# Two attentions, one network: the weight split of 24 chunks by casting and adding transfers in place of VectorE's subtraction

## The chip, the core and the metric

One Trainium2 chip, one core. The metric is the device time of one execution in microseconds, as the median of several runs; a profile of one further execution shows what every engine did in it. The engines are TensorE (matmuls, PE), VectorE (DVE), ScalarE (ACT), GpSimd (POOL) and SyncE (SP, which here only issues transfers).

## The reference

Two blocks over 512 tokens of width 1024, everything in float32. The parts that matter here are two of many projections:

```python
def dilated_layer(...):                       # first block, second layer
    qz = h @ w_in                             # 1024 x 4096: 24 query heads of 128, and z
    q = rms_norm(q, q_norm_g) * (HEAD_DIM ** -0.5)
    ...                                       # attention of 8 heads in each of three groups, dilation 1, 4, 16
    o = jnp.sum(alpha[..., None] * jnp.stack(outs), axis=0)
    y = o.reshape(bsz, s, B_WIDTH) * jax.nn.silu(z)
    return x + gate * (y @ w_out)

def hybrid_mixer(...):                        # second block
    proj = u @ w_in                           # queries, keys, values, convolution input, gates g
    y_a = chunked_attention(q, k, v, rel_table) @ w_attn_out
    y_b = conv_module(c_in, ...)
    gates = jax.nn.sigmoid(g + gate_bias)
    merged = gates[..., :D_MODEL] * y_a + gates[..., D_MODEL:] * y_b
    return merged @ w_out
```

Before them stand a gated MLP and the shared keys and values, around them two feed-forward layers.

## The kernel before

**Split products.** TensorE multiplies in a float32 format of fewer bits (fp32r). So each operand is a sum of a high part (the value rounded to that format) and a low part (what is left, rounded again), and each product is three matmuls: high x high, low x high, high x low. A weight chunk is 128 x 2048 floats, 1 MB. It goes through four steps in one of two slots (chunk number modulo 2) of the tiles raw, w_high and w_low:

1. SyncE loads it into raw with two transfers of 0.5 MB (`put`, L464 for a pair of columns, L455 of others). It first waits for w_ready, that is, until the chunk two before it in the same slot has been split.
2. ScalarE copies raw to w_high, which rounds (`high_part`, L1326). It waits for the load and, through tile_ready, until TensorE has used the chunk two before.
3. VectorE writes w_low = raw - w_high (`low_part`, L1830) and counts up w_ready. For the first two chunks of phase bo GpSimd does it (L675).
4. TensorE waits for w_ready (`chunk`) and uses both parts.

**Order.** There is no scheduler: each engine has its program written out by hand, and semaphores join them. A step stands in an engine's program where the author put it, and whatever stands behind it waits too.

**The qz stage** (phase qz, 16 chunks, some 510 to 773 us, and then bo). Each chunk gives two tiles of 512 tokens (`tile_half`, L891 to L893, 24 matmuls a tile); four tiles, two chunks, are one head: the queries of its three groups and its z. Between the halves of each tile TensorE does a part of the attention of the head before: scores (L909, L915), transposes of the probabilities (L929, L934), in the second slot the weighted sums (L956, L963), in the fourth the sums of the squares of the queries (L433). VectorE makes the score rows (L2181, L2166), maxima (L2192) and the scaling (L2207); ScalarE the exponentials (L1528) and all evacuations (L1512, L1513, L1517). ScalarE's high part of the next chunk stands behind the evacuation of the first tile of a chunk, VectorE's low part at the beginning of the slot after that.

**The gates stage** (phase gates, 8 chunks, some 1317 to 1452 us) is built the same way round the 32 rows of the second attention (`gate_half`, L1247 to L1249; softmax2 and scale2 on VectorE, L2489 to L2505). VectorE also does the steps of the convolution there (L2443) and its norm. ScalarE's high part stands four rows apart, early in each chunk, VectorE's low part one row behind it. At its end GpSimd adds four tiles (`tile_sum`).

## Time and profile before

| what | value |
|---|---|
| three runs | 1919.34, 1919.51, 1920.83 us; median 1919.51 |
| the profiled execution | 1920.68 us, its span 1919.0 us |
| TensorE matmuls | 1829.7 us busy (95%), 8618 of them |
| TensorE weight loads | 1493.1 us (78%) |
| VectorE | 1047.5 us (55%) |
| ScalarE | 736.6 us (38%) |
| GpSimd | 52.7 us (3%) |
| low parts on VectorE (L1830) | 149, 337.1 us, 2263 ns each |
| high parts on ScalarE (L1326) | 151, 284.6 us, 1885 ns each |
| TensorE's granted clock, mean | 0.989 |

A matmul of 512 columns shows 0.39 us but one starts every 0.23 us, since they are pipelined. So 95% does not mean that TensorE is at its limit all the time; the chain that ended last and the idle times of single stages tell more. The number in square brackets behind a row of a timeline is the idle time of that engine just before it and what ended it.

### The profile page before, as it was taken

The page shows a single profiled execution, that of the slowest core. Times are in us where ns is not written, and L with a number is a line of the kernel's source. Part 1 is how long each engine was busy: PE and PEld are TensorE (multiplying, and loading weights), DVE is VectorE, ACT ScalarE, POOL GpSimd, SP SyncE. Part 2 cuts the span into 40 slices and gives each one's busy share as a digit, 9 for nine tenths or more (in the row PEclk, how much of TensorE's full clock was granted, in tenths as well). Part 3 has the DMA queues.
Part 4 walks back from the last instruction along what each step waited for, and adds up shares of the span by engine and source line. Part 5 has one row for each costly group of instructions (what it writes and reads, how often), then busy time and mean ns, then how long its engine had stood idle before and what let it go on. Part 6 is the DMA issues. An engine that isn't in the chain of part 4 may idle for free.

```text
span 1919.0 us, 22232 instructions
## 1 busy us (share of the span) xinstructions
PE 1829.7 (95%) x8618; PEld 1493.1 (78%) x8618; DVE 1047.5 (55%) x1498; ACT 736.6 (38%) x1008; POOL 52.7 (3%) x103
## 2 busy tenths in 40 slices
PE   4999999989999999999999999999999999999998
PEld 3788888856877777778888887987667888888887
DVE  6336666458566667654444314699876453333223
ACT  4445554224355555432322214323453342223212
POOL 1000001000000000100000000000000000000000
PEclk8999999989999999999999999999999999999999
DMA  8346565521322212233333232232223323342321
GB/s 331 134 131 190 175 176 173 152 77 66 88 66 66 66 50 62 66 94 104 88 111 97 101 108 88 78 120 66 66 66 105 93 76 100 88 120 77 121 88 66
DMA packets 246679, 201.10 MB, mean 105 GB/s; under 512 B 6386, under 2 KB 225860, under 8 KB 245572
## 3 DMA queue, kind: packets, MB, share of 16 engines
q1 hardware_dynamic: 238048, 166.25, 29.3%
q0 software_dynamic: 8064, 33.56, 5.0%
q8 instruction: 55, 0.90, 0.2%
q14 instruction: 28, 0.23, 0.0%
q10 hardware_dynamic: 484, 0.16, 0.0%
HBM read 197.83 MB, written 2.11 MB: 104 GB/s over the span
## 4 chain that ended last, share of the span: by engine, by line
PE 77%; DVE 13%; ACT 5%; issue 3%; DMA 1%; DVEq 0%; SPq 0%; POOL 0%; ACTq 0%; POOLq 0%
PE acc L700 13%; PE acc L701 13%; PE acc L702 13%; PE sc L1066 6%; DVE s_s_row L2166 4%; PE acc L1066 3%; DVE s_w_low L1830 2%; PE tr L1066 2%; ACT s_w_high L1326 2%; PE ob L1066 2%; PE misc L1066 2%; PE sc L701 1%; PE sc L702 1%; DMA s_ada_w<-in_a_ada_w 1%; PE sc L700 1%
## 5 line engine op out<-in xcount | busy, mean ns | idle before, releaser
L1830 DVE TENSOR_TENSOR s_w_low<-s_raw,s_w_high 128x2048 fp32r<-128x2048 f32 (+1 forms) x149 | 337.1, 2263 | 356.2 <-ACT s_w_high L1326 356.1
L1326 ACT ACTIVATE s_w_high<-s_raw 128x2048 fp32r<-128x2048 f32 x151 | 284.6, 1885 | 205.0 <-PE acc L1066 167.7
L700 PE MATMUL acc<-s_h_high,s_w_high 128*128 128x512 f32 x880 | 345.1, 392 | 1.6 <-DVE s_sg L2402 1.6
L701 PE MATMUL acc<-s_h_low,s_w_high 128*128 128x512 f32 x880 | 342.5, 389 | 0.0
L702 PE MATMUL acc<-s_h_high,s_w_low 128*128 128x512 f32 x880 | 342.5, 389 | 0.0
L700 PEld LDWEIGHTS acc<-s_h_high,s_w_high 128*128 128x128 f32 x880 | 165.3, 188 | 37.6 <-issue 4.0
L702 PEld LDWEIGHTS acc<-s_h_high,s_w_low 128*128 128x128 f32 x880 | 165.2, 188 | 34.2
L701 PEld LDWEIGHTS acc<-s_h_low,s_w_high 128*128 128x128 f32 x880 | 165.3, 188 | 33.7 <-issue 0.2
L1702 ACT ACTIVATE s_hid_high<-s_hd 128x512 fp32r<-128x512 f32 x44 | 27.8, 632 | 219.3 <-DVE s_hd L2411 119.0
L891 PE MATMUL acc<-s_h_high,s_w_high 128*128 128x512 f32 x256 | 107.6, 420 | 2.2 <-DVE s_w_low L1830 1.4
L700 PE MATMUL acc<-s_b_high,s_w_high 128*128 128x512 f32 x224 | 91.5, 409 | 11.7 <-DVE s_b_low L1879 7.7
L893 PE MATMUL acc<-s_h_high,s_w_low 128*128 128x512 f32 x256 | 101.0, 394 | 0.0
L892 PE MATMUL acc<-s_h_low,s_w_high 128*128 128x512 f32 x256 | 100.6, 393 | 0.0
L701 PE MATMUL acc<-s_b_low,s_w_high 128*128 128x512 f32 x224 | 88.7, 396 | 0.0
L702 PE MATMUL acc<-s_b_high,s_w_low 128*128 128x512 f32 x224 | 88.6, 396 | 0.0
L2443 DVE SCALAR_TENSOR_TENSOR s_cy<-s_glu,s_cols,s_cy 128x512 f32<-128x512 f32 x120 | 81.1, 744 | 0.0
L2166 DVE SCALAR_TENSOR_TENSOR s_s_row<-sc,s_tiny,s_bias 32x128 f32<-32x128 f32 (+3 forms) x256 | 76.0, 297 | 4.0
L700 PEld LDWEIGHTS acc<-s_b_high,s_w_high 128*128 128x128 f32 x224 | 42.8, 191 | 26.1 <-issue 13.1
L2404 DVE TENSOR_TENSOR s_hd<-s_rstd,acc 128x512 f32<-128x512 f32 x22 | 15.1, 687 | 87.9 <-PE acc L702 87.9
L891 PEld LDWEIGHTS acc<-s_h_high,s_w_high 128*128 128x128 f32 x256 | 48.6, 190 | 13.1 <-DVE s_w_low L1830 2.1
L893 PEld LDWEIGHTS acc<-s_h_high,s_w_low 128*128 128x128 f32 x256 | 48.3, 189 | 11.0
L892 PEld LDWEIGHTS acc<-s_h_low,s_w_high 128*128 128x128 f32 x256 | 48.7, 190 | 9.0
(460 smaller groups left out, 3354.4 us busy)
## 6 DMA issues: line engine op xcount, KB each, us to landing
s_raw<-in_a_w_in SPq DMA_DIRECT2D x48, 512.0 KB, 5.0
s_raw<-in_ffn_w_gate SPq DMA_DIRECT2D x44, 512.0 KB, 4.0
s_raw<-in_ffn_w_up SPq DMA_DIRECT2D x44, 512.0 KB, 5.2
s_raw<-in_ffn_w_down SPq DMA_DIRECT2D x40, 512.0 KB, 4.1
s_raw<-in_w_in SPq DMA_DIRECT2D x36, 512.0 KB, 4.4
s_raw<-in_b_w_in SPq DMA_DIRECT2D x32, 512.0 KB, 4.8
s_ada_w<-in_b_ada_w POOLq DMA_DIRECT2D x24, 512.0 KB, 5.0
s_ada_w<-in_a_ada_w POOLq DMA_DIRECT2D x8, 1024.0 KB, 12.4
```

Source lines behind the costliest of these rows:

```text
L700: pe.matmul(bank[b][:, :], w_high[:, o:o + P], hi, start=(k == 0), stop=False, skip_group_check=grouped)
L701: pe.matmul(bank[b][:, :], w_high[:, o:o + P], lo, start=False, stop=False, skip_group_check=grouped)
L702: mm = pe.matmul(bank[b][:, :], w_low[:, o:o + P], hi, start=False, stop=(k == nk - 1), skip_group_check=grouped)
L891: pe.matmul(acc[b][:, :], w_high[:, o:o + P], hi, start=(k == 0), stop=False, skip_group_check=True)
L892: pe.matmul(acc[b][:, :], w_high[:, o:o + P], lo, start=False, stop=False, skip_group_check=True)
L893: mm = pe.matmul(acc[b][:, :], w_low[:, o:o + P], hi, start=False, stop=(k == KD - 1), skip_group_check=True)
L1066: mm = pe.matmul(row_bank[t][h][:, :], lhs, rhs[:, o + h * T:o + (h + 1) * T], start=(k == n == 0), stop=(ends and n == 2), skip_group_che ...
L1326: act.activation(w_high[:, part], raw[:, part], ACT.Copy).then_inc(w_high_ready, 1)
L1702: act.activation(hid_high[n][:, :], hd[b][:, :], ACT.Copy).then_inc(hid_high_ready, 1)
L1830: dve.tensor_tensor(w_low[:, w], raw[:, w], w_high[:, w].bitcast(F32), ALU.subtract).then_inc(w_ready, 1)
L2166: ins = dve.scalar_tensor_tensor(out=row[t * QUAD:(t + 1) * QUAD, w0 + (g - 1) * w:w0 + g * w], in0=sc[g][own_rows, t * P:t * P + w], scal ...
L2443: dve.scalar_tensor_tensor(out=cy_n, in0=glu[:, i + n * GW:i + n * GW + T], scalar=col("conv_dw_w_2", i * CT + n), in1=cy_n, op0=ALU.mult, ...
```

## The change

For 24 chunks, qz 1 to 15, the first two of bo and gates 1 to 7, the split is made in another way:

- GpSimd issues a **casting transfer** raw to w_high when the slot is free (it waits for the load and for tile_ready).
- ScalarE, at the place where it made the high part, writes the **negated high part** of raw to w_low (`negated`: the same copy with scale -1 and the same rounding).
- GpSimd, behind ScalarE's semaphore low_negated, issues an **adding transfer** of raw onto w_low: w_low = raw - high.
- TensorE (`chunk`) and SyncE (`wait_slot`) wait for the landings of both, high_cast and low_added, in place of w_ready. The counts of w_ready and w_high_ready for the other chunks are corrected (`by_engines`, `moved`), and two of SyncE's loops are written out.
- VectorE's 22 low parts and GpSimd's two are gone. GpSimd's tile_sum stands ahead of the transfers of gates 4.

```diff
+BY_QUEUE = [C0["qz"] + j for j in range(1, 16)] + [C0["bo"], C0["bo"] + 1] + [C0["gates"] + g for g in range(1, 8)]
+def by_engines(c):
+    return c + 1 - sum(m <= c for m in BY_QUEUE)
+def slot_use(c):
+    return sum(m <= c and m % 2 == c % 2 for m in BY_QUEUE)
...
 def wait_slot(q, s):
...
+                if isinstance(q, int) and before in BY_QUEUE:
+                    sp.wait_ge(high_cast[s], 16 * slot_use(before))
+                    sp.wait_ge(low_added[s], 16 * slot_use(before))
...
-            for s in range(2):
-                pool.wait_ge(w_high_ready, C0["bo"] + s + 1)
-                w = slice(s * SLOT, (s + 1) * SLOT)
-                pool.tensor_tensor(w_low[:, w], raw[:, w], w_high[:, w].bitcast(F32), ALU.subtract).then_inc(w_ready, 1)
+            def by_queue(c, tiles):
+                s = c % 2
+                w = slice(s * SLOT, (s + 1) * SLOT)
+                pool.wait_ge(w_landed[s], 32 * (c // 2) + 32)
+                pool.wait_ge(tile_ready, tiles)
+                pool.dma_start(w_high[:, w], raw[:, w]).then_inc(high_cast[s], 16)
+                pool.wait_ge(low_negated, BY_QUEUE.index(c) + 1)
+                pool.dma_start(w_low[:, w], raw[:, w], accum_op=ALU.add).then_inc(low_added[s], 16)
+            for j in range(1, 16):
+                by_queue(C0["qz"] + j, T0["qz"] + 2 * (j - 1))
             for s in range(2):
+                by_queue(C0["bo"] + s, TILES_END["qz"] - 2 * (1 - s))
...
-            tile_sum()
+            for g in range(1, 8):
+                if g == 4:
+                    tile_sum()
+                by_queue(C0["gates"] + g, T0["gates"] + 2 * (g - 1))
...
             def chunk(c):
-                pe.wait_ge(w_ready, c + 1)
+                if isinstance(c, int) and c in BY_QUEUE:
+                    pe.wait_ge(high_cast[c % 2], 16 * slot_use(c))
+                    pe.wait_ge(low_added[c % 2], 16 * slot_use(c))
...
+            def negated(c, tiles):
+                s = c % 2
+                w = slice(s * SLOT, (s + 1) * SLOT)
+                act.wait_ge(w_landed[s], 32 * (c // 2) + 32)
+                act.wait_ge(tile_ready, tiles)
+                act.activation(w_low[:, w], raw[:, w], ACT.Copy, scale=-1.0).then_inc(low_negated, 1)
...
                     if t is not None and t % 2 == 0 and t < 4 * NQ - 2:
-                        next_high(q0 + t // 4, t // 2 % 2, t0 + t)
+                        negated(C0["qz"] + t // 2 + 1, t0 + t)
...
-                    if low is not None:
-                        next_low(*low)
-                        low = None
...
-                if n % 4 == 1:
+                if n == H2 * TT - 3:
                     next_low(q0 + n // 8, n // 4 % 2)
```

VectorE in the qz stage, in the first slots of a head (s_yf is the product of the attention's output and z, s_s_row a score row). Before:

```order
L2206 RECIPROCAL s_tiny<-s_tiny 128x1 [waits p_ready]
L2207 TENSOR_SCALAR s_s_row_132<-s_s_row_132,s_tiny 128x512 [waits dve_own]
L1830 TENSOR_TENSOR s_w_low<-s_raw,s_w_high 128x2048 [waits w_high_ready]
L2218 TENSOR_TENSOR s_yf_124<-ob,s_zb_142 128x512 [waits h_ready,pv_ready,h_high_ready,evac1]
L2181 SCALAR_TENSOR_TENSOR s_s_row_133<-sc,s_tiny,s_bias 128x256 [waits p_turned,scores_ready]
```

and in the changed kernel:

```order
L2274 RECIPROCAL s_tiny<-s_tiny 128x1 [waits p_ready]
L2275 TENSOR_SCALAR s_s_row_132<-s_s_row_132,s_tiny 128x512 [waits dve_own]
L2286 TENSOR_TENSOR s_yf_125<-ob,s_zb_143 128x512 [waits h_ready,pv_ready,h_high_ready,evac1]
L2249 SCALAR_TENSOR_TENSOR s_s_row_133<-sc,s_tiny,s_bias 128x256 [waits p_turned,scores_ready]
L2234 SCALAR_TENSOR_TENSOR s_s_row_133<-sc,s_tiny,s_bias 32x96 x8
```

The subtraction and its wait for ScalarE are gone from between the scaling and the product; nothing else changed places.

GpSimd from the end of the first block's set-up on. Before:

```order
L668 AFFINE_SELECT s_dist<-s_dist 128x128 [waits pool_own]
L668 AFFINE_SELECT s_dist<-s_dist 128x128 [waits dist_thinned]
L675 TENSOR_TENSOR s_w_low<-s_raw,s_w_high 128x2048 [waits w_high_ready] x2
L682 TENSOR_TENSOR s_ln_220<-s_cy 128x512 [waits conv_step]
L682 TENSOR_TENSOR s_ln_221<-s_cy 128x512
```

and in the changed kernel, where the first pairs of 17 stand behind the set-up:

```order
L697 AFFINE_SELECT s_dist<-s_dist 128x128 [waits pool_own]
L697 AFFINE_SELECT s_dist<-s_dist 128x128 [waits dist_thinned]
L707 DMA s_w_high<-s_raw 128x2048 [waits tile_ready,w_landed1]
L709 DMA s_w_low<-s_raw 128x2048 [waits low_negated]
L707 DMA s_w_high<-s_raw 128x2048 [waits tile_ready,w_landed0]
L709 DMA s_w_low<-s_raw 128x2048 [waits low_negated]
```

GpSimd's queue is now a casting and an adding transfer in turn, each behind a wait of its own.

## Rows read from the trace of the kernel before

**Rows 1.** Chain that ended last, by line, 560 to 735 us (qz stage).

```profile
by line: DVE s_s_row L2166 27.5%; issue 17.2%; ACT s_w_high L1326 11.4%; DVE s_w_low L1830 8.0%; DVE s_tiny L2192 6.4%; DVE s_s_row L2181 5.1%; ACT L1517 3.7%; ACT s_s_row L1528 3.0%; ACT s_bias L1471 2.8%; ACT s_q_squares L1513 2.8%; ACT s
```

**Rows 2.** Timeline of TensorE, one head: start, duration, line, tiles, [idle before].

```profile
597.56 0.50 PE L891 MATMUL acc<-s_h_high,s_w_high 128*128 128x512 f32 x1
...
601.36 0.70 PE L909 MATMUL sc<-s_kT,s_qT 128*128 128x256 f32 x2 [0.77 <-DVE s_tiny L2238]
...
616.39 0.48 PE L891 MATMUL acc<-s_h_high,s_w_high 128*128 128x512 f32 x1
...
627.16 0.85 PE L433 MATMUL ob<-s_q_squares,s_ones 128*32 128x384 f32 x8 [1.27 <-ACT s_q_squares L1513]
...
631.46 0.49 PE L891 MATMUL acc<-s_h_high,s_w_high 128*128 128x512 f32 x1
```

**Rows 3.** Timeline of ScalarE in the same head.

```profile
609.53 0.72 ACT L1528 ACTIVATE s_s_row<-s_s_row,s_tiny 128x512 f32<-128x512 f32 x1 [0.88 <-DVE s_tiny L2193]
...
611.20 1.91 ACT L1326 ACTIVATE s_w_high<-s_raw 128x2048 fp32r<-128x2048 f32 x1
...
625.34 0.62 ACT L1528 ACTIVATE s_s_row<-s_s_row,s_tiny 128x384 f32<-128x384 f32 x1 [2.09 <-DVE s_tiny L2193]
...
627.17 1.91 ACT L1326 ACTIVATE s_w_high<-s_raw 128x2048 fp32r<-128x2048 f32 x1
```

**Rows 4.** Timeline of VectorE, its subtractions around the same head.

```profile
595.22 2.29 DVE L1830 TENSOR_TENSOR s_w_low<-s_raw,s_w_high 128x2048 fp32r<-128x2048 f32 x1 [2.41 <-ACT s_w_high L1326]
...
613.14 2.29 DVE L1830 TENSOR_TENSOR s_w_low<-s_raw,s_w_high 128x2048 fp32r<-128x2048 f32 x1 [2.08 <-ACT s_w_high L1326]
```

**Rows 5.** Timelines, opening of qz: ScalarE's high parts, TensorE's first matmuls of chunks 1 to 3.

```profile
516.38 1.92 ACT L1326 ACTIVATE s_w_high<-s_raw 128x2048 fp32r<-128x2048 f32 x1
...
520.68 0.50 PE L891 MATMUL acc<-s_h_high,s_w_high 128*128 128x512 f32 x1
...
527.42 1.92 ACT L1326 ACTIVATE s_w_high<-s_raw 128x2048 fp32r<-128x2048 f32 x1
...
532.70 0.39 PE L891 MATMUL acc<-s_h_high,s_w_high 128*128 128x512 f32 x1
...
544.01 1.91 ACT L1326 ACTIVATE s_w_high<-s_raw 128x2048 fp32r<-128x2048 f32 x1
...
548.30 0.50 PE L891 MATMUL acc<-s_h_high,s_w_high 128*128 128x512 f32 x1 [1.39 <-DVE s_w_low L1830]
```

**Rows 6.** Transfers: issues 235 to 300 us (last: us to landing); GpSimd's queue, 330 to 392.

```profile
s_ada_w<-in_b_ada_w POOLq DMA_DIRECT2D x11, 512.0 KB, 3.9
...
q0 software_dynamic: 860, 3.14, 14.1%
```

**Rows 7.** TensorE after a gap; two stretches (engines' busy us, PEclk, DMA share, GB/s).

```profile
469.24 0.62 PE L700 MATMUL acc<-s_b_high,s_w_high 128*128 128x512 f32 x1 [3.43 <-ACT s_k_sq L1452]
...
469.20:472.80 3.60, 3.56 (x9) 2.85 (x10) 3.56 (x4) 0.46 (x1) 0.00 (x0) 0.53 0.00 0
...
593.30:600.40 7.10, 7.10 (x38) 5.17 (x38) 5.02 (x12) 4.94 (x6) 0.00 (x0) 1.00 0.19 54
```

**Rows 8.** Timeline of VectorE, the scaling of 448 columns, without and under GpSimd's subtraction.

```profile
755.76 0.45 DVE L2207 TENSOR_SCALAR s_s_row<-s_s_row,s_tiny 128x448 f32<-128x448 f32 x1
...
781.70 2.16 DVE L2207 TENSOR_SCALAR s_s_row<-s_s_row,s_tiny 128x448 f32<-128x448 f32 x1
```

**Rows 9.** Gates: chain by line 1316 to 1353; waits 1316 to 1452; timelines of one chunk.

```profile
by line: DVE s_cy L2443 32.6%; DVE s_w_low L1830 11.9%; DVE s_tiny L2496 9.9%; DVE s_s_row L2505 7.1%; issue 6.6%; DVE s_s_row L2489 6.0%; PE acc L1247 4.1%; DVE s_s_row L2492 3.6%; DVE s_v L2471 3.5%; DVE s_tiny L2497 2.9%; PE acc L1249 2.
...
PEld misc L1218 <- DVE s_s_row L2505: 8.5, 6, 2.2
...
1369.10 0.49 PE L1247 MATMUL acc<-s_h_high,s_w_high 128*128 128x512 f32 x1
...
1373.23 1.92 ACT L1326 ACTIVATE s_w_high<-s_raw 128x2048 fp32r<-128x2048 f32 x1
...
1385.89 0.50 PE L1247 MATMUL acc<-s_h_high,s_w_high 128*128 128x512 f32 x1
```

More of the change, by code:

```diff
@@ L330, in build @@
         w_high_ready, w_ready = sem("w_high_ready"), sem("w_ready")
+        high_cast = [sem("high_cast0"), sem("high_cast1")]
+        low_negated, low_added = sem("low_negated"), [sem("low_added0"), sem("low_added1")]
         tile_ready = sem("tile_ready")
@@ L449, in _ @@
         def _(sp):
+            moved = 0
             def wait_slot(q, s):
-                if not isinstance(q, int) or q > 0:
-                    sp.wait_ge(x_landed, 16 * TT)
-                    sp.wait_ge(w_ready, 2 * q + s - 1)
+                before = 2 * q + s - 2
+                if isinstance(q, int) and q == 0:
+                    return
+                sp.wait_ge(x_landed, 16 * TT)
+                if isinstance(q, int) and before in BY_QUEUE:
+                    sp.wait_ge(high_cast[s], 16 * slot_use(before))
+                    sp.wait_ge(low_added[s], 16 * slot_use(before))
+                elif isinstance(q, int):
+                    sp.wait_ge(w_ready, by_engines(before))
+                else:
+                    sp.wait_ge(w_ready, 2 * q + (s - 1 - moved))
             def column(n0):
@@ L550, in _ @@
             q0 = C0["bo"] // 2
-            with sp.Fori(0, 2) as i:
+            for i in range(2):
                 for s in range(2):
                     chunk_wide(i + q0, s, W["b_out"], i * 512 + s * 2 * P)
+            moved = MOVED_QZ
             def ffn(l, post, pre=None):
@@ L583, in _ @@
             q0 = C0["gates"] // 2
-            with sp.Fori(0, 4) as i:
+            for i in range(4):
                 for s in range(2):
@@ L587, in _ @@
                     chunk_paired(i + q0, s, W["in2"], n0, W["in2"], n0 + D)
+            moved = MOVED_GATES
             q0 = C0["outs"] // 2
@@ L707, in product @@
                         between(k)
+            moved = 0
             def chunk(c):
-                pe.wait_ge(w_ready, c + 1)
+                if isinstance(c, int) and c in BY_QUEUE:
+                    pe.wait_ge(high_cast[c % 2], 16 * slot_use(c))
+                    pe.wait_ge(low_added[c % 2], 16 * slot_use(c))
+                elif isinstance(c, int):
+                    pe.wait_ge(w_ready, by_engines(c))
+                else:
+                    pe.wait_ge(w_ready, c + (1 - moved))
             def sum_square(n, k):
@@ L1170, in ffn @@
                 by_rows(f"dn{l}", lambda k: hid_high[k], lambda k: hid_low[k], hid_ready, (l - 1) * FFK)
+            moved = MOVED_QZ
             ffn(1)
@@ L1312, in _ @@
             first_chunks("wo", "gu2", 6)
+            moved = MOVED_GATES
             ffn(2)
@@ L1560, in _ @@
             a = NQ - 1
-            high_part(bo_q, 0, t0 + 4 * NQ - 2)
+            negated(C0["bo"], t0 + 4 * NQ - 2)
             stores(a - 1, 3)
@@ L1564, in _ @@
             leave(4 * NQ - 1)
-            high_part(bo_q, 1, TILES_END["qz"])
+            negated(C0["bo"] + 1, TILES_END["qz"])
             row_exp(a, 1)
@@ L1795, in _ @@
                     gate(n // 2 - 1)
-                if n % 4 == 0:
+                if n == H2 * TT - 4:
                     next_high(q0 + n // 8, n // 4 % 2, t0 + n // 2)
+                elif n % 4 == 0:
+                    negated(C0["gates"] + n // 4 + 1, t0 + n // 2)
                 conv_norm(n - LN_AT)
@@ L1824, in _ @@
             own = Chain(dve, dve_own)
+            moved = 0
             def low_part(q, s):
-                dve.wait_ge(w_high_ready, 2 * q + (s + 1))
+                if isinstance(q, int):
+                    dve.wait_ge(w_high_ready, by_engines(2 * q + s))
+                else:
+                    dve.wait_ge(w_high_ready, 2 * q + (s + 1 - moved))
                 w = slice(s * SLOT, s * SLOT + chunk_width(q, s))
@@ L2248, in _ @@
                         scale(*before)
-                    if low is not None:
-                        next_low(*low)
-                        low = None
                     if n == 3:
@@ L2265, in _ @@
                         y_rest(s - 2)
-                    if t is not None and t % 2 == 0 and t < 4 * NQ - 2:
-                        low = q0 + t // 4, t // 2 % 2
             scale(a - 1, 3)
@@ L2295, in low_of_x @@
                    .then_inc(h_ready, 1)
-            dve.wait_ge(w_ready, C0["bo"] + 2)
+            dve.wait_ge(w_ready, by_engines(C0["bo"] + 1))
             for i in range(KD):
@@ L2577, in _ @@
             q0, t0 = C0["outs"] // 2, T0["outs"]
+            moved = MOVED_GATES
             for b in range(2):
```

1 line of the change is left out of this document (added).

## The prediction

> **What bounds the kernel now.** The page comes first: TensorE is the engine with the most work, so the first question is where it does not run freely. The view of the chain that ended last, taken for the middle of the attention stage of the first block (560 to 735 us), answers it for that stage: VectorE's score rows (L2166) hold 27.5%, and the two halves of the weight split, ScalarE's high part (L1326) and VectorE's low part (L1830), hold 11.4% and 8.0% [rows 1]. So it is a ring of VectorE and ScalarE that sets the pace there, not the matmuls. The timeline of TensorE tells how far it is behind: one head of the attention takes two chunks, from 597.56 to 616.39 (I call it A) and on to 631.46 (B), 18.8 and 15.1 us, 33.9 in all, and inside them TensorE stands idle only 0.77 us before the scores and 1.27 us before the sums of squares [rows 2]. TensorE's own work is thus 18.0 and 13.8 us a chunk. **That is the first thing to see:** the change frees VectorE, but however free it is, a head can shrink by 2.0 us only.
>
> The second is what stands between a chunk's high part and TensorE's first matmul on it. ScalarE's high part is not made when the slot comes free (at the start of the chunk before) but after the evacuation of a tile of that chunk. In A it runs 611.20 to 613.11, which is 15.55 us into the chunk, and TensorE needs the result at 616.39, 3.3 us later. In B it ends at 629.08, 12.7 us into the chunk, and TensorE wants it at 631.46, 2.4 us later [rows 2, 3]. VectorE's subtraction takes 2.29 us of this and just fits, though VectorE had been idle 2.08 and 2.41 us for it [rows 4]. In the opening of the stage the gaps from ScalarE's end to TensorE's start are 2.38 us (518.30 to 520.68), 3.36 (529.34 to 532.70) and 2.38 (545.92 to 548.30); the last of these starts already waits 1.39 us for the subtraction [rows 5].
>
> **Part 1, the subtraction is replaced by an adding transfer: the term that decides.** ScalarE's instruction stays where it is, with the same shape and the same source, only its target and sign differ: 1.91 us as before. After it GpSimd issues a transfer of 1 MB that reads raw and the negated high part and writes their sum, and TensorE waits for its landing. Call X the time from ScalarE's end to TensorE's start. TensorE's start of the next chunk cannot be earlier than ScalarE's end plus X, so each of the 15 chunks from qz 1 to qz 15 has a length of (ScalarE's end) + X unless TensorE's own work is longer.
>
> No row of the trace shows an adding transfer, so X has bounds. GpSimd's transfers of 0.5 MB land after 3.9 us (median of 11) and six of them take 14.1% of 16 engines in 62 us, which is 1.45 us each, so 2.9 us for 1 MB; the fixed part is 2.45 us [rows 6]. As a plain copy the adding one would take 2.45 + 2.9 = 5.35 us, with some 0.15 us for the two semaphores X = 5.5. It reads two operands for each one that it writes; if the reads set its pace, it is 2.45 + 5.8 + 0.15 = 8.4. I take 7.8, close to the upper bound because two reads are what the instruction asks for, and somewhat below since both come from on-chip memory and the 3.9 us includes a read of HBM (an estimate). The Trainium skill (Collectives: The Full Stack, section "The bandwidth ceiling: the fold count and why AG ≠ RS ≠ AR") says that a reducing transfer runs at half the speed of a copy, since two sources are read through the same ring; by that rule X is the 8.4 above, and the sum would be 9 us higher than mine.
>
> Now the relief. VectorE no longer waits for ScalarE and no longer subtracts, so its rows are 2 to 4 us earlier, and what ScalarE waited for VectorE goes: 0.88 us before 609.53 in A and 2.09 us before 625.34 in B [rows 3]; in A TensorE's own 0.77 us goes as well [rows 2]. ScalarE's negated part then ends 15.55 - 0.77 - 0.88 = 13.9 us into A and 12.7 - 2.1 = 10.6 us into B. A head becomes 13.9 + 10.6 + 2 x 7.8 = 40.1 us in place of 33.9: **6.2 us more, five times** (heads 2 to 6): +31.0. TensorE stands still 3.7 us at the end of A and 4.6 us at the end of B. In the last head only its A has such an end: 13.9 + 7.8 - 18.8 = +2.9. In the opening each start moves by X less its gap [rows 5]: 5.4 + 4.4 + 5.4, and a fourth one with B's gap and B's relief 7.8 - 2.4 - 2.1 = 3.3, together +18.5. Sum of this part: **+52.4**.
>
> **Part 2, TensorE's clock.** At 469.24 TensorE came back after 3.43 us without work, and in the following 3.6 us the granted clock was 0.53, the lower of its two levels (1.2 of 2.4 GHz) for nearly the whole stretch. In the stretch 593.3 to 600.4, after one of the 1.2 us gaps, it stayed at 1.00 [rows 7]. The new stalls of 3.7 to 5.4 us are of the first kind. The price of one is 0.47 x 3.6 = 1.7 us, and it adds in full, because the tile that ScalarE waits for comes later by as much. It is nothing where the clock holds; I take 1.7 for each of the 15: **+25.5**.
>
> **Part 3, the casting transfer.** Pool issues it when the chunk before the last is used up, at the very start of A or B, and it lands some 5.5 us later (the copy's price) where TensorE wants it after 15 us or more. It is covered by some 10 us of matmuls and costs nothing; from a duration of 15 us on it would be what TensorE waits for. Queued behind it on GpSimd is only the adding transfer of the same chunk. What it moves past on SyncE: the load of raw for a slot now waits for the adding transfer's landing, 5 us later than before, but its chunk is wanted a whole chunk later: nothing.
>
> **Part 4, the end of the stage.** GpSimd's two subtractions go. Under the second, VectorE's scaling at 781.70 took 2.16 us, against 0.45 us for its like elsewhere [rows 8], on a path where VectorE leads: -1.7. GpSimd's subtraction took longer than VectorE's, so the two bo chunks lose less than 15 others do, and I count nothing for them.
>
> **Part 5, the gates stage.** Here ScalarE's part is early: 1373.23 + 1.92 is 6.1 us into the chunk that starts at 1369.10, and the next starts at 1385.89; with X = 7.8 the sum lands 2.9 us before, so nothing is stalled there unless X is over 10. VectorE is the bound in the first 37 us: the low part holds 11.9% of the chain there, 4.4 us [rows 9]. Over the whole stage TensorE waits 8.5 us for VectorE's scaled rows at the costliest of these waits [rows 9]; I take 3.6 of that, since only some of these rows stand behind a subtraction. **-8.0**.
>
> **The sum.** 52.4 - 1.7 + 25.5 - 8.0 = +68.2 on the profiled run's own 1920.68 us (span 1919.0) gives 1988.9; that run lies 1.2 us above the median of 1919.51, so the forecast is **1988 us**.
>
> **Rivals.** (a) The adding transfer is no slower than a copy. X = 5.5 takes 2.3 us from each of 15 ends: 52.4 - 34.5 = 17.9 for part 1, stalls of 2.3 us and less in A and B that may or may not cost clock (0 to 14), so +8 to +22: 1928 to 1942. For it: the engines are idle when it starts. Against it: two reads. (b) **The other side: the fixed part is shorter on chip than from HBM, and VectorE's relief wins.** Its place is again the end of A and B. Each us of X is worth 15 us, so without clock costs the 42.7 us of parts 1, 4 and 5 are gone at X = 5.0, and from there down the kernel is faster; at X = 4.5 it is 1913 us, and if X falls to 3.2, B's slack (13.8 - 10.6), TensorE's own work is the bound, the heads give back 2.0 us each, and the time is about 1900. For it: VectorE holds so much of the chain [rows 1]. Against it: even half the bytes took 3.9 us. The Trainium skill (DMA: Bandwidth & Descriptors, section "Anatomy of one DMA") fits 2.0 us plus the bytes at 436 GB/s for such a transfer, 4.4 us here; by that X is 4.6 and the time 1914. (c) The addition is slower than two reads, or it queues with the raw load or with the next casting transfer, which is issued while it is under way as soon as TensorE stalls. At X = 12 each of 15 ends costs 4.2 us more: 2051 us, and the gates stage would begin to stall as well.
>
> **Chances.** The forecast's case, X between 5.6 and 10: 0.62. (a) and (b) together, X below 5.6: 0.22, of which 0.12 lie below 4.8 us and are faster by over 0.2%, 0.05 are within 0.2% (some 4 us, what a measurement can tell from no change) and 0.05 slower. (c): 0.16. So faster 0.12, same 0.05, slower 0.83. The range takes in (a) wholly and (b) down to X = 4.8 (1918), and (c) up to about 12 (2055).
>
> **What would show it.** Right: in the qz stage TensorE's first matmul of a chunk waits 3 to 6 us for the adding transfer's landing, ScalarE's part ends about 13.9 and 10.6 us into A and B, the landing comes 7 to 8 us after issue, the granted clock falls below 1 in most slices between 510 and 800 us, and the gates stage is some 8 us shorter. Wrong: landings of 5 us or less, a clock that stays at 1.00 in spite of the stalls (my 25.5 us), ScalarE's part still bound by VectorE, or waits for the landing in the gates stage.

## The result and the profile after

| | time, us |
|---|---|
| before, four runs on the same chip | median 1919.81, 1919.34 to 1920.83 |
| changed kernel, four runs | median 1978.28, 1976.40 to 1983.87 |
| ratio | 1.0309, 95% interval 1.0296 to 1.0321 |
| profiled execution of the changed kernel | 1976.5, its span 1974.9 |

The change makes the kernel 3.1% slower, some 58 us. The forecast was 1988 us and a range of 1918 to 2055; the median lies 10 us below the forecast and inside the range. Which steps held and which were mis-sized is told below.

The page of the changed kernel first: engines, the DMA queue that GpSimd issues on, the shares of the chain that ended last, TensorE's matmuls on the high parts in the stage, and the two new transfers (number, size, median us from issue to landing).

```profile
PE 1844.4 (93%) x8618; PEld 1506.1 (76%) x8618; DVE 995.6 (50%) x1476; ACT 737.5 (37%) x1008; POOL 77.2 (4%) x149
...
q0 software_dynamic: 14976, 83.89, 14.9%
...
PE 85%; DVE 7%; issue 4%; ACT 2%; DMA 1%; DVEq 0%; SPq 0%; POOL 0%; ACTq 0%; POOLq 0%
...
L942 PE MATMUL acc<-s_h_high,s_w_high 128*128 128x512 f32 x256 | 115.3, 450 | 63.3 <-issue 62.5
...
s_w_high<-s_raw POOLq DMA_DIRECT2D x24, 1024.0 KB, 6.9
s_w_low<-s_raw POOLq DMA_DIRECT2D x24, 1024.0 KB, 7.0
```

VectorE is relieved by 51.9 us (1047.5 to 995.6), as the change says, and the kernel is slower all the same. TensorE stood idle for 63.3 us ahead of these matmuls, where the kernel before shows 2.2 for its line (L891). The trace puts 62.5 of that down to "issue", that is, to nothing that it names, but they are the waits at the starts of the 15 chunks, and each of these starts comes 0.09 us after the landing of the chunk's adding transfer. In a run below, the same wait carries the transfer's name.

The chain that ended last, by line, over the stretch of [rows 1]:

```profile
by line: issue 21.9%; PE acc L942 20.4%; PE acc L943 18.8%; PE acc L944 18.7%; PE ob L1007 4.1%; PE sc L966 4.1%; PE sc L960 3.9%; PE ob L1014 3.5%; PE misc L985 2.0%; PE ob L451 1.8%; PE tr L980 1.8%
```

VectorE's 27.5% for the score rows is gone, and so are the two halves of the split. What is left is TensorE's own work and the waits for the landing (21.9% of "issue"). The ring of VectorE and ScalarE no longer sets the pace; a new one does: a tile's evacuation, ScalarE's negated part, the transfer, the next chunk. Its members, in the head that answers to [rows 2 to 4]: TensorE's first matmuls of four chunks with the idle time before them, and two matmuls further on.

```profile
608.61 0.47 PE L942 MATMUL acc<-s_h_high,s_w_high 128*128 128x512 f32 x1 [3.00 <-issue]
...
626.90 0.47 PE L942 MATMUL acc<-s_h_high,s_w_high 128*128 128x512 f32 x1 [4.50 <-issue]
...
627.73 0.63 PE L942 MATMUL acc<-s_h_high,s_w_high 128*128 128x512 f32 x1
...
649.48 0.47 PE L942 MATMUL acc<-s_h_high,s_w_high 128*128 128x512 f32 x1 [3.01 <-issue]
...
650.25 0.39 PE L942 MATMUL acc<-s_h_high,s_w_high 128*128 128x512 f32 x1
...
667.79 0.47 PE L942 MATMUL acc<-s_h_high,s_w_high 128*128 128x512 f32 x1 [4.50 <-issue]
```

ScalarE's negated parts in the same stretch, and GpSimd's two issues behind one of them:

```profile
617.59 1.91 ACT L1387 ACTIVATE s_w_low<-s_raw 128x2048 fp32r<-128x2048 f32 x1
...
640.17 1.91 ACT L1387 ACTIVATE s_w_low<-s_raw 128x2048 fp32r<-128x2048 f32 x1
...
658.48 1.91 ACT L1387 ACTIVATE s_w_low<-s_raw 128x2048 fp32r<-128x2048 f32 x1
```

```profile
642.38 0.88 POOL L709 DMA_DIRECT2D s_w_low<-s_raw  x1 [19.33 <-ACT s_w_low L1387]
646.58 0.55 POOL L707 DMA_DIRECT2D s_w_high<-s_raw  x1 [3.32 <-PE acc L944]
```

Chunk A runs from 626.90 to 649.48, 22.6 us, chunk B to 667.79, 18.3 us: 40.9 us a head in place of 33.9 (the mean of the five heads is 41.8). ScalarE's part ends at 642.08, GpSimd issues at 642.38, the data land 7.0 us later at 649.39, TensorE starts at 649.48. So X, the time from ScalarE's end to TensorE's start, is 7.40 us; it is 7.38 to 7.43 in eleven of the 15 ends, 7.62 in one, and 7.99 to 8.52 in three. In these three the trace shows no packet of a raw load between issue and landing, but one or two packets of 8 or 16 KB of an instruction queue on the same DMA engines, and in the twelve others none.

The clock, in two stretches of 4.3 us behind such a stall (columns as in [rows 7]):

```profile
626.90:631.20 4.30, 4.30 (x12) 3.39 (x13) 0.00 (x0) 0.71 (x3) 0.00 (x0) 0.60 1.05 314
649.40:653.70 4.30, 4.22 (x19) 3.52 (x20) 0.73 (x2) 0.73 (x2) 0.00 (x0) 1.00 1.02 307
```

Behind the stall of 4.50 us the granted clock is 0.60 in the mean, mostly the lower level, and a matmul takes 0.63 us where it takes 0.39 otherwise. Behind the stall of 3.01 us it stays at 1.00. The mean from 509 to 830 us is 0.92.

GpSimd's subtractions are gone, and the scaling that stood under the second of them [rows 8] is back at its usual length:

```profile
847.83 0.45 DVE L2275 TENSOR_SCALAR s_s_row<-s_s_row,s_tiny 128x448 f32<-128x448 f32 x1
```

In the gates stage nothing waits for a landing; two starts of chunks on TensorE, and the chain from 1379 to 1416 us, which answers to [rows 9]:

```profile
1379.85 0.50 PE L1299 MATMUL acc<-s_h_high,s_w_high 128*128 128x512 f32 x1
...
1395.77 0.50 PE L1299 MATMUL acc<-s_h_high,s_w_high 128*128 128x512 f32 x1
```

```profile
by line: DVE s_cy L2505 32.5%; DVE s_tiny L2558 10.0%; PE acc L1299 7.3%; DVE s_s_row L2567 7.1%; issue 6.5%; DVE s_s_row L2551 6.0%; PE acc L1301 5.6%; PE acc L1300 5.6%; DVE s_s_row L2554 3.6%; DVE s_v L2533 3.5%; DVE s_tiny L2559 2.9%; P
```

The low part's 11.9% is gone from it and VectorE's convolution steps hold the same share as before.

**Where the time went**, by TensorE's first matmul of a chunk (us; the last two columns are runs told below):

| stretch | before | after | matmuls in the stalls | early part |
|---|---|---|---|---|
| opening, qz chunks 0 to 3 | 54.0 | 76.4 | 71.6 | 50.5 |
| heads 2 to 6, chunks 4 to 13 | 169.5 | 209.0 | 197.5 | 156.8 |
| chunk 14, last A | 18.8 | 22.9 | 21.4 | 17.8 |
| chunk 15 to the first gates chunk | 564.7 | 562.4 | 559.3 | 559.3 |
| the eight gates chunks | 134.2 | 126.9 | 127.0 | 127.0 |

The three rows of the qz stage give +66.0 us, the others -2.3 and -7.2, and the stage begins 0.6 us earlier: +55.9, which is the difference of the spans (1974.9 and 1919.0).

### The profile page after: what moved, and what is told of

Read it like the earlier page. It is cut to its first block, busy times and chain, and to the rows that moved or that the text cites. A ratio compares the mean times of both kernels' runs of the same rounds, so it can differ in the third digit from the quotient of the medians.

```text
span 1974.9 us, 22214 instructions
## 1 busy us (share of the span) xinstructions
PE 1844.4 (93%) x8618; PEld 1506.1 (76%) x8618; DVE 995.6 (50%) x1476; ACT 737.5 (37%) x1008; POOL 77.2 (4%) x149
## 4 chain that ended last, share of the span: by engine, by line
PE 85%; DVE 7%; issue 4%; ACT 2%; DMA 1%; DVEq 0%; SPq 0%; POOL 0%; ACTq 0%; POOLq 0%
PE acc L743 12%; PE acc L744 12%; PE acc L745 12%; PE sc L1117 5%; PE acc L942 3%; PE acc L944 3%; PE acc L943 3%; PE acc L1117 3%; PE tr L1117 2%; PE ob L1117 2%; PE misc L1117 2%; PE sc L745 1%; PE sc L744 1%; PE sc L743 1%; DMA s_ada_w<-in_a_ada_w 1%
## 5 line engine op out<-in xcount | busy, mean ns | idle before, releaser
L1898 DVE TENSOR_TENSOR s_w_low<-s_raw,s_w_high 128x2048 fp32r<-128x2048 f32 (+1 forms) x127 | 286.7, 2258 | 304.5 <-ACT s_w_high L1379 304.4
L743 PE MATMUL acc<-s_h_high,s_w_high 128*128 128x512 f32 x880 | 345.1, 392 | 1.6 <-DVE s_sg L2464 1.6
L745 PE MATMUL acc<-s_h_high,s_w_low 128*128 128x512 f32 x880 | 342.5, 389 | 0.0
L744 PE MATMUL acc<-s_h_low,s_w_high 128*128 128x512 f32 x880 | 342.5, 389 | 0.0
L1379 ACT ACTIVATE s_w_high<-s_raw 128x2048 fp32r<-128x2048 f32 (+1 forms) x127 | 238.8, 1880 | 204.5 <-PE acc L1117 167.7
L743 PEld LDWEIGHTS acc<-s_h_high,s_w_high 128*128 128x128 f32 x880 | 165.3, 188 | 37.4 <-issue 4.1
L745 PEld LDWEIGHTS acc<-s_h_high,s_w_low 128*128 128x128 f32 x880 | 165.2, 188 | 34.5
L744 PEld LDWEIGHTS acc<-s_h_low,s_w_high 128*128 128x128 f32 x880 | 165.3, 188 | 33.6 <-issue 0.2
L942 PE MATMUL acc<-s_h_high,s_w_high 128*128 128x512 f32 x256 | 115.3, 450 | 63.3 <-issue 62.5
L942 PEld LDWEIGHTS acc<-s_h_high,s_w_high 128*128 128x128 f32 x256 | 52.9, 207 | 78.1 <-issue 66.8
L943 PE MATMUL acc<-s_h_low,s_w_high 128*128 128x512 f32 x256 | 107.9, 422 | 0.0
L944 PE MATMUL acc<-s_h_high,s_w_low 128*128 128x512 f32 x256 | 107.9, 421 | 0.0
L2249 DVE SCALAR_TENSOR_TENSOR s_s_row<-sc,s_tiny,s_bias 128x256 f32<-128x256 f32 (+1 forms) x32 | 14.3, 447 | 106.3 <-PE sc L966 68.2
L1543 ACT ACTIVATE s_pT<-tr 128x256 f32<-128x256 f32 (+1 forms) x32 | 11.3, 354 | 145.4 <-PE tr L980 145.4
L743 PEld LDWEIGHTS acc<-s_b_high,s_w_high 128*128 128x128 f32 x224 | 42.4, 189 | 28.3 <-issue 13.2
L944 PEld LDWEIGHTS acc<-s_h_high,s_w_low 128*128 128x128 f32 x256 | 53.0, 207 | 12.8
```

The source lines that it names most:

```text
L743: pe.matmul(bank[b][:, :], w_high[:, o:o + P], hi, start=(k == 0), stop=False, skip_group_check=grouped)
L744: pe.matmul(bank[b][:, :], w_high[:, o:o + P], lo, start=False, stop=False, skip_group_check=grouped)
L745: mm = pe.matmul(bank[b][:, :], w_low[:, o:o + P], hi, start=False, stop=(k == nk - 1), skip_group_check=grouped)
L942: pe.matmul(acc[b][:, :], w_high[:, o:o + P], hi, start=(k == 0), stop=False, skip_group_check=True)
L943: pe.matmul(acc[b][:, :], w_high[:, o:o + P], lo, start=False, stop=False, skip_group_check=True)
L944: mm = pe.matmul(acc[b][:, :], w_low[:, o:o + P], hi, start=False, stop=(k == KD - 1), skip_group_check=True)
```

## The experiments

The theory: the loss is X, the adding transfer behind a ScalarE part that comes late in the chunk, plus the clock that falls in the stalls; the casting transfer is covered; VectorE's relief is real but only the gates stage can use it as the change stands. Rivals: the transfers crowd each other on the DMA engines; the clock's fall costs nothing of its own; the gates stage gains for another reason; GpSimd's waits or the place of a step are no part of it.

### Only the gates stage by the queue

```diff
-BY_QUEUE = [C0["qz"] + j for j in range(1, 16)] + [C0["bo"], C0["bo"] + 1] + [C0["gates"] + g for g in range(1, 8)]
+BY_QUEUE = [C0["qz"] + j for j in ()] + [C0["bo"] + s for s in ()] + [C0["gates"] + g for g in range(1, 8)]
```

The other chunks get back ScalarE's high part and VectorE's or GpSimd's low part at their old places, here and in the other runs that shorten the list.

> Only gates 1 to 7 are split by the queue; the chunks of qz and bo are split by ScalarE, VectorE and GpSimd as in the kernel before. Theory (the loss lies wholly in qz, where the adding transfer stands behind a late ScalarE part; in the gates stage ScalarE's part is early and VectorE is the bound, so the landings are hidden and the relief counts): the gates stage is 7 to 8 us shorter, nothing else changes, the time is 1912 us, ratio 0.996. Rival (the gates stage of the changed kernel was shorter only because it started at another moment, or the relief is made up later): 1918 to 1921 us.

Measured: 1914.15 us beside 1920.42 for the kernel before, ratio 0.9965 (0.9951 to 0.9978). The eight gates chunks take 127.0 us as in the changed kernel, and the qz heads 33.9 us as before. So this part of the change is a gain by itself, of 6.3 us by the medians.

### Only qz and bo by the queue

```diff
-BY_QUEUE = [C0["qz"] + j for j in range(1, 16)] + [C0["bo"], C0["bo"] + 1] + [C0["gates"] + g for g in range(1, 8)]
+BY_QUEUE = [C0["qz"] + j for j in range(1, 16)] + [C0["bo"] + s for s in range(2)] + [C0["gates"] + g for g in ()]
```

> The 15 chunks of qz and the two of bo are split by the queue, the gates chunks by ScalarE and VectorE as before. Theory: first matmul of bo 66 us later than in the kernel before, gates stage as long as before (136 us), time 1984 us. Rival (the gates stage pays or gains by itself in another way, or the two stages depend on each other): more than 3 us away from 1984.

Measured: 1984.97 us in one run. The heads of qz take 41.7 us in the mean, beside 41.8 in the changed kernel, and the gates chunks have the lengths of the kernel before (18.1, 18.1, 16.2, 16.8 us for the first four). The losses and gains of the two runs, +64.6 and -6.3 us, add up to +58.3, where the changed kernel has +58.5, so the two stages do not depend on each other.

### A copy in place of the adding transfer

```diff
-                pool.dma_start(w_low[:, w], raw[:, w], accum_op=ALU.add).then_inc(low_added[s], 16)
+                if c < C0["bo"]:
+                    pool.dma_start(w_low[:, w], raw[:, w]).then_inc(low_added[s], 16)
+                else:
+                    pool.dma_start(w_low[:, w], raw[:, w], accum_op=ALU.add).then_inc(low_added[s], 16)
```

in by_queue. The condition takes in the chunks of qz alone; those of bo, which the expectation names too, kept the adding transfer. This kernel leaves out the remainder: the low part in qz is the rounded weight itself.

> In qz and bo the adding transfer is a plain casting copy of raw onto w_low, at the same place and behind the same waits; so the low part there is the rounded weight itself and not the remainder. Gates as in the changed kernel. Theory (the time that the adding transfer needs is what counts, and it is longer than a copy since it reads two operands; a casting transfer alone landed 4.2 us after issue, so the time from ScalarE's end to TensorE's start falls from 7.4 to 4.6 us): each of 15 chunk ends comes 2.8 us earlier, 42 us, and TensorE stalls 1.7 us at most, which keeps the clock up, another 20 us: 1910 to 1920 us. Rival 1 (the landing is long because the transfer meets others on the DMA engines, or because of the wait chain, not because it adds): landing still near 7 us, time 1970 or more. Rival 2 (the clock does not hold at stalls of 1.7 us): 1930 to 1940 us.

Measured: 1916.87 us in one run. The transfers of that run from 585 to 780 us, and TensorE's starts of chunks:

```profile
s_w_low<-s_raw POOLq DMA_DIRECT2D x12, 1024.0 KB, 4.2
```

```profile
607.51 0.47 PE L945 MATMUL acc<-s_h_high,s_w_high 128*128 128x512 f32 x1 [1.65 <-issue]
...
625.71 0.47 PE L945 MATMUL acc<-s_h_high,s_w_high 128*128 128x512 f32 x1 [0.19 <-issue]
```

The same bytes at the same place behind the same waits land after 4.2 us in place of 7.0, X is 4.55 us, and 61 us of the loss are gone. It is the addition that takes the time, not the wait chain nor other transfers: the casting transfers and the raw loads are as many as before. Behind stalls of 1.65 us the clock stayed at 1.00 in all these heads; in the opening it fell behind one of 3.59 us.

### Matmuls in the stalls

```diff
+FILL = {j: 13 if j % 2 == 0 else 8 for j in range(4, 16)}
+FILL.update({1: 16, 2: 12, 3: 22})
...
-                if b == h == 0:
-                    chunk(C0["qz"] + t // 2)
                 if h == 0:
                     pe.wait_ge(evac[b], TQ + t // 2)
+                if b == h == 0:
+                    for _ in range(FILL.get(t // 2, 0)):
+                        pe.matmul(acc[b][:, :], h_high[:, 0:P], h_high[:, 0:T], start=True, stop=True)
+                    chunk(C0["qz"] + t // 2)
```

> The changed kernel with 8 (odd chunks) or 13 (even chunks) matmuls of 128x512 into the tile's own bank ahead of each wait for a qz chunk (16, 12 and 22 for chunks 1 to 3), whose result is overwritten; they fill most of the stall at each chunk end but none is meant to last longer than it. Theory (about 24 us of the loss are the lower clock after the stalls): TensorE is idle 1.5 us or less at each end, the clock stays at 1.00, the time is 1955 us (1950 to 1962), with the landings at the same distance from ScalarE's end. Rival (the clock's fall costs nothing since the chunk's end is set by the landing anyway, or the clock falls in spite of the matmuls): 1974 to 1985 us.

Measured: 1958.04 us, ratio 1.0190 (1.0174 to 1.0206) to the kernel before, 20.2 us below the changed kernel. TensorE's timeline at the end of a B, and the clock behind it (columns as above):

```profile
618.79 2.69 PE L941 MATMUL acc<-s_h_high 128*128 128x512 f32 x11
...
623.02 0.47 PE L948 MATMUL acc<-s_h_high,s_w_high 128*128 128x512 f32 x1 [1.54 <-DMA s_w_low<-s_raw]
```

```profile
623.00:627.30 4.30, 4.28 (x24) 3.73 (x24) 0.00 (x0) 0.70 (x3) 0.00 (x0) 1.00 1.06 318
```

The stall now names the transfer. With it kept short, the clock is 1.00 through the whole qz stage, and in heads 2 to 6 ScalarE's part ends 13.6 us into A and 10.9 into B. The three rows of qz in the table are 17.8 us shorter than in the changed kernel, with X unchanged at 7.4 but for one end (7.39 in place of 8.52). So the clock costs 17 to 18 us in this stage. From chunk 15 on the trace is 3.1 us shorter as well, and the stage begins 2.9 us later. Adding matmuls whose result nobody reads gives back a third of the loss.

### The adding transfer in two halves

```diff
-                pool.dma_start(w_low[:, w], raw[:, w], accum_op=ALU.add).then_inc(low_added[s], 16)
+                if c < C0["bo"]:
+                    for h in range(2):
+                        w = slice(s * SLOT + h * SLOT // 2, s * SLOT + (h + 1) * SLOT // 2)
+                        pool.dma_start(w_low[:, w], raw[:, w], accum_op=ALU.add).then_inc((high_cast, low_added)[h][s], 16)
...
```

TensorE waits for the first half ahead of a chunk's first tile, for the second ahead of its second.

> The changed kernel with the adding transfer of each qz chunk issued as two of 0.5 MB, one behind the other; TensorE waits for the first ahead of the chunk's first tile and for the second ahead of its second tile. Theory (what decides is when TensorE's data have landed behind ScalarE's late part; 1.45 us to the first packet and 5.55 us for the bytes): the first half lands 4.2 us after its issue, ScalarE's end to TensorE's start is 4.6 us, and the kernel comes to that of the plain copy, 1917 us (1912 to 1925). Rival (the two halves share the DMA engines, so the first lands as late as both): 6.5 to 7.5 us to its landing, 1970 to 1980 us.

Measured: 1929.2 us in one run, above what the theory allowed. The first half lands 4.6 us after its issue and the second 7.2 us after the same moment, so the halves do not land together; the second follows the first. X is 4.9 us. TensorE in one head:

```profile
609.64 0.50 PE L955 MATMUL acc<-s_h_high,s_w_high 128*128 128x512 f32 x1 [2.02 <-DMA s_w_low<-s_raw]
...
629.84 0.50 PE L955 MATMUL acc<-s_h_high,s_w_high 128*128 128x512 f32 x1 [0.57 <-DMA s_w_low<-s_raw]
...
645.69 0.50 PE L955 MATMUL acc<-s_h_high,s_w_high 128*128 128x512 f32 x1 [2.00 <-DMA s_w_low<-s_raw]
```

The miss of 12 us against the copy's run has two parts. X is 0.35 us longer, which is 5 us over 15 ends. And behind stalls of 2.0 us the clock falls at some A (the one at 609.64 takes 20.2 us) and holds at others (the one at 645.69 takes 18.6 us), where it never fell behind 1.65 us.

### ScalarE's part first in the slot

```diff
                 for n in range(4):
                     t = slot_tile(s, n)
+                    if t is not None and t % 2 == 0 and t < 4 * NQ - 2:
+                        negated(C0["qz"] + t // 2 + 1, t0 + t)
...
                         store_g12(s - 1, n - 1)
-                    if t is not None and t % 2 == 0 and t < 4 * NQ - 2:
-                        negated(C0["qz"] + t // 2 + 1, t0 + t)
```

> The changed kernel with one step moved: in qz ScalarE writes the negated part first in the slot in which the chunk before it starts, ahead of the stores and the exponential of that slot, in place of behind the evacuation; in the kernel with the matmuls in the stalls ScalarE stands idle there for 7.4 us (A) and 5.8 us (B). Theory (the place behind the evacuation is what exposes the landing): the adding transfer has landed by 13 us into each chunk, TensorE does not wait for it, the clock stays at 1.00, and VectorE's and ScalarE's relief counts as well: heads of 32 to 33 us in place of 40.9, time 1903 us (1895 to 1912), below the kernel before. Rival (transfers and raw loads crowd on the DMA engines so that the landing is late anyhow, or ScalarE's 1.9 us at the start of a slot hold up the exponentials): 1920 us or more.

Measured: 1891.25 us, ratio 0.9855 (0.9838 to 0.9871) to the kernel before, faster than expected. TensorE's starts of three chunks, ScalarE's parts, and the chain from 560 to 715 us:

```profile
590.53 0.48 PE L942 MATMUL acc<-s_h_high,s_w_high 128*128 128x512 f32 x1
...
608.30 0.48 PE L942 MATMUL acc<-s_h_high,s_w_high 128*128 128x512 f32 x1
...
621.96 0.47 PE L942 MATMUL acc<-s_h_high,s_w_high 128*128 128x512 f32 x1
```

```profile
595.90 1.91 ACT L1387 ACTIVATE s_w_low<-s_raw 128x2048 fp32r<-128x2048 f32 x1
...
612.10 1.92 ACT L1387 ACTIVATE s_w_low<-s_raw 128x2048 fp32r<-128x2048 f32 x1
```

```profile
by line: PE acc L944 23.8%; PE acc L942 23.6%; PE acc L943 23.3%; PE sc L966 5.8%; PE ob L1007 5.8%; PE sc L960 5.5%; PE ob L1014 4.9%; PE misc L985 2.7%; PE ob L451 2.5%; PE tr L980 2.3%
```

The chain is TensorE alone. A takes 17.8 us and B 13.6, 31.35 a head, without any idle time at a chunk's start. The adding transfer still takes 7.0 us, but ScalarE's part ends 7.3 and 5.7 us into the chunk, so the landing comes 3 us before it is wanted in A and 0.6 in B, in one B only 0.1. One moved step turns +58 us into -28. The 12 us beyond the expectation are the heads (31.35 us, not 32 to 33), the opening (50.5 us where the kernel before takes 54.0) and the stretch from chunk 15 on (559.3 and 564.7). Of the 5.4 us of this stretch 4.2 are gained before 790 us, at the end of the stage, 1.7 of them by the effect told in the last run. The other 1.2 come near 1200 us, where the granted clock is 0.52 in the kernel before (1199.9 to 1206.9 us) and 0.76 here (1179 to 1186); why it differs there is open.

### Casting transfer and VectorE's subtraction, without ScalarE

```diff
+HYBRID = [C0["qz"] + j for j in range(1, 16)]
...
+                if isinstance(q, int) and c in HYBRID:
+                    dve.wait_ge(high_cast[s], 16 * cast_use(c))
```

in low_part, and for these chunks neither high_part nor negated nor an adding transfer.

> qz 1 to 15: the high part by the casting transfer, no step of ScalarE at all, and the low part by VectorE's subtraction at its old place, behind the casting transfer's landing; bo as in the kernel before; gates as in the changed kernel. Theory (the casting transfer is covered wholly, only the adding one is exposed; and the chunk is ready without ScalarE): TensorE waits for no split, VectorE's 2.1 and 2.4 us of waiting for ScalarE and ScalarE's 1.9 us go, heads of 32 to 33.9 us, time 1905 us (1900 to 1914). Rival (VectorE's 2.3 us of subtraction are what bounds the heads, whoever makes the high part): heads of 33.9 us as in the kernel before, 1913 us.

Measured: 1895.20 us, ratio 0.9875 (0.9859 to 0.9892). Two starts of A on TensorE and a subtraction of VectorE between them:

```profile
592.11 0.48 PE L960 MATMUL acc<-s_h_high,s_w_high 128*128 128x512 f32 x1
...
623.47 0.48 PE L960 MATMUL acc<-s_h_high,s_w_high 128*128 128x512 f32 x1
```

```profile
603.64 2.28 DVE L1924 TENSOR_TENSOR s_w_low<-s_raw,s_w_high 128x2048 fp32r<-128x2048 f32 x1
```

Again 31.35 us a head (17.77 and 13.58), though VectorE does the 2.28 us of every subtraction. So the casting transfer is covered, as is the subtraction: what held both chains was not VectorE's work. That it was the late place of ScalarE's part, and not the 1.9 us that this part takes, is shown by the next run. Both sides had put this run too high, at 1905 and 1913 us.

### The kernel before with ScalarE's high part first in the slot

The same move of one step as above, with high_part in place of negated, no transfer anywhere.

> The kernel before (no casting or adding transfer anywhere) with ScalarE's high part of the qz chunks first in the slot, as in the run with the early negated part. Theory (the place of ScalarE's part matters by itself; VectorE still subtracts 2.3 us a chunk but no longer waits for ScalarE): 1911 us (1905 to 1917), that is 6 to 10 us above the kernel with the early negated part, of which 6 us are the gates stage. Rival (the queue's part of the work is what makes the early version faster, not the place): 1919 to 1921 us.

Measured: 1902.38 us, ratio 0.9910 (0.9893 to 0.9926). The same three engines:

```profile
592.17 0.48 PE L950 MATMUL acc<-s_h_high,s_w_high 128*128 128x512 f32 x1
...
623.52 0.48 PE L950 MATMUL acc<-s_h_high,s_w_high 128*128 128x512 f32 x1
```

```profile
597.53 1.91 ACT L1387 ACTIVATE s_w_high<-s_raw 128x2048 fp32r<-128x2048 f32 x1
```

```profile
603.70 2.28 DVE L1909 TENSOR_TENSOR s_w_low<-s_raw,s_w_high 128x2048 fp32r<-128x2048 f32 x1
```

31.35 us a head once more. The place is worth 17 us without any change to who computes what. Its span is 13.2 us above that of the version with transfers (1901.3 and 1888.1): 7.2 of them are the gates stage (134.2 and 127.0 us), 4.3 lie between chunk 15 and the gates (563.6 and 559.3), 1.2 of them again where the clock is low near 1180 us, and 1.1 in the opening (51.5 and 50.5), and the stage begins 0.6 later. Here too the expectation, 1911 us, was too high, for the same reason as above.

### The queue in bo and gates, not in qz

The run just told, with bo and gates 1 to 7 by the queue.

> The version with ScalarE's part first in the slot, but with qz 1 to 15 split by ScalarE's high part and VectorE's subtraction; only bo and gates 1 to 7 are split by the queue. Theory (in qz the gain is that of ScalarE's place alone, since TensorE runs there without a gap in the versions of both kinds, 31.35 us a head): 1892 us (1890 to 1895), equal to the version with the adding transfers in qz (1891) but for 1 us in the opening. Rival (the transfers in qz are worth something of their own, by what VectorE is spared): 1896 us or more.

Measured: 1893.78 us, ratio 0.9861 (0.9846 to 0.9876), beside 0.9855 (0.9838 to 0.9871) for the version with adding transfers in qz. The intervals overlap nearly wholly. In the traces the two differ in qz by 1.1 us, in the opening (chunk 3 takes 14.65 and 13.57 us); the rest of the 3.9 us between the spans lies ahead of the stage and behind it. So once ScalarE's part is early, 15 pairs of transfers in qz are worth 1 us, which the times alone cannot tell from nothing.

### Only bo by the queue

```diff
-BY_QUEUE = [C0["qz"] + j for j in range(1, 16)] + [C0["bo"], C0["bo"] + 1] + [C0["gates"] + g for g in range(1, 8)]
+BY_QUEUE = [C0["qz"] + j for j in ()] + [C0["bo"] + s for s in range(2)] + [C0["gates"] + g for g in ()]
```

> The kernel before with only the first two chunks of bo split by the queue. Theory (GpSimd's subtractions held up VectorE's scaling, 2.16 us in place of 0.45, and TensorE waits 1.72 us for it at 784 us): that wait is gone, and the last head's other waits are a little shorter; 1.7 to 3 us less, ratio 0.998 to 0.9985. Rival (the landing of the adding transfer for bo, some 8 to 10 us behind ScalarE's late part, is what the stage then waits for): same or slower, ratio 1.000 or more.

Measured: 1918.55 us, ratio 0.9990 (0.9981 to 0.9999). VectorE's scaling that took 2.16 us [rows 8]:

```profile
781.65 0.45 DVE L2286 TENSOR_SCALAR s_s_row<-s_s_row,s_tiny 128x448 f32<-128x448 f32 x1
```

TensorE's wait of 1.72 us for it is gone, and from chunk 15 to the gates stage the trace is 2.0 us shorter (562.7 in place of 564.7). The instruction takes 2.16 or 2.17 us in all four kernels in which GpSimd subtracts for bo (the kernel before among them), and 0.45 or 0.46 in the others. GpSimd's subtraction at the same time was thus what slowed VectorE's instruction.

## Why the prediction was right, and where its terms were off

**What bounds the kernel, right in kind, too small in size.** The ring of VectorE and ScalarE is what kept a head at 33.9 us. But a head could shrink by 2.55 us, not by 2.0: TensorE's own work is 17.77 and 13.58 us (four versions show it), where I took 18.0 and 13.8. Nor did I see where the ring was weakest: not in VectorE's share of the chain, but in ScalarE's place in the order. The chain gave ScalarE's high part 11.4%, and a step that waits for nothing but a free slot needs no place in a ring.

**Part 1, X: the mechanism was right, the size a little high.** X measured 7.4 us against 7.8 (an estimate between 5.5 and 8.4): the transfer 7.0 where 7.65 had been taken, the two semaphores 0.39 where 0.15 had. Over 15 ends that is 6 us, of which later landings at three ends give 1.5 back. With the clock held up by the matmuls in the stalls, part 1 alone can be read: 48.2 us against 52.4 (opening 17.6 against 18.5, heads 28.0 against 31.0, last A 2.6 against 2.9). A head takes 39.5 us there, against my 40.1. The relief was sized well: ScalarE's part ends 13.6 and 10.9 us into A and B at the full clock, where I had 13.9 and 10.6. In the changed kernel itself A's end comes at 15.2, since A starts at the low clock.

The first packet of an adding transfer comes 1.45 us after its issue and the last byte at 7.0, of a casting one that meets no other transfer 1.12 and 4.2 us: 5.5 us for the bytes against 3.1, a factor of 1.8. The Trainium skill (Collectives: The Full Stack, section "The bandwidth ceiling: the fold count and why AG ≠ RS ≠ AR") puts a reducing transfer at half the speed of a copy for its two reads; the trace agrees within a tenth for the bytes, while the part before the first packet does not double. By the rule of "DMA: Bandwidth & Descriptors", section "Anatomy of one DMA", of the Trainium skill, a transfer of this size takes 4.4 us (an estimate from the page's fit): the trace agrees for the casting transfer (4.2) and for the copy (4.2), not for the adding one (7.0). Rival (b) needed an X of 5.0 or less and fell with the measured 7.4.

**Part 2, the clock: this is the term that missed most.** 17.8 us against 25.5. I let every one of 15 stalls cost 1.7 us. The stalls at the end of each B, 4.5 us, did bring the clock down, all six of them; those at the end of A, 3.0 to 4.1 us, left it at 1.00 in four of six. With the three of the opening, the clock fell at 11 of 15 ends. That it falls below 1 in most slices between 510 and 800 us held (in stretches of 49 us from 494 us on the mean is 0.84 to 0.97); the step that failed is the price of 1.7 us at every end.

**Part 3, the casting transfer costs nothing: held.** It took 4.2 us alone and up to 9.9 where it met other transfers, 6.9 in the median, longer than the 5.5 I gave it, and was covered all the same. It was issued not at the start of a chunk but while the adding transfer was still under way (at 663.40 us, 2.7 us behind it), as rival (c) had feared; what became longer was the casting transfer (7.5 us), not the adding one (7.0). In the run that left the adding transfer away it set nothing either.

**Part 4: held.** -1.7 forecast; -1.6 by the times of the run with bo alone, in its trace -1.8 up to TensorE's start behind the scaling, and -2.0 up to the gates stage. That the changed kernel's trace shows -2.3 over the stretch is in part luck: 1.1 of it come near 1200 us, where the clock is low for a shorter time (0.79 from 1265 to 1273 us, against 0.52 from 1199.9 to 1206.9 in the kernel before).

**Part 5, the gates stage: held.** 7.2 us shorter in the trace against 8.0, and 6.3 by the times of the run with that part alone. No landing is waited for, as forecast from ScalarE's end 6.1 us into the chunk: the adding transfers land 1.4 to 4.2 us before they are wanted, against the 2.9 forecast.

**The sum.** Forecast +68.2, measured +55.9 between the spans. The difference of 12.3: clock 7.7, part 1 4.2, chunk 15 and what follows 0.6, an earlier start of the stage 0.6, less 0.8 in gates; that makes 12.3. Rivals (a) and (c) fell with X at 7.4. What the prediction had not asked is the question that the change raises: why ScalarE's part stands where it does.

## What to carry to other kernels

When work moves from an engine to a transfer, look first at how late its input is made: a landing of 7 us costs nothing behind a part that is early in the chunk (gates) and 3 to 5 us a chunk behind one that is late (qz). Before taking work off an engine that holds much of the chain, try an earlier place for the step that it waits for; here this gave 17 us with no other change, and the relief itself gave 1 us on top in qz, by the traces alone. And price a stall with the clock that it costs: here 18 us of a loss of 66.

## What had not been expected of the hardware

- An adding transfer of 1 MB within the chip took 7.0 us at most ends, up to 8.1 where a packet or two of an instruction queue ran beside it, and 10.1 once, for a chunk of bo, behind a casting transfer and beside 1 MB of loads. A copy or cast of the same bytes took 4.2 alone. Both halves of an adding transfer, issued one behind the other, were down at 7.2: splitting it costs 0.2 us and gives the first half 2.4 us earlier.
- The length of a stall does not tell alone whether the clock falls. It stayed at 1.00 behind 3.0 and 3.6 us at the end of A in the changed kernel and fell behind some stalls of 2.0 us at the end of B in the run with halves. What else decides was not tried.
- VectorE's 0.45 us instruction took 2.16 us while GpSimd subtracted 1 MB, and 0.45 again without that (run with bo alone).
